# Weight slabs of 1 MB sent singly or in pairs: a transformer layer step on eight cores

## The edit

From the first slab of the up projection (118) to slab 247, two slabs go in one transfer of 2 MB into two neighbouring slots. The ring becomes one tensor, so that a transfer can write two slots. A pair is issued when the two slabs that lay in its slots have been used and the pair two before it has landed, so two pairs are on their way. The first pair, 118 and 119, waits for the landing of slab 115. Both slabs of a pair are signalled by the semaphore of the even slot. Slabs 248 and 249 go as before, once the pair 244 and 245 has landed.

```diff
+PAIRED = range(AT["up", 0], LAST - 1)
...
-        raw = [sb(f"raw{s}", [P, SLAB]) for s in range(RING)]
+        ring = sb("raw", [P, RING, SLAB])
+        raw = [ring[:, s, :] for s in range(RING)]
...
+        def signalled_by(g):
+            return g - g % 2 if g in PAIRED else g
...
+                if g in PAIRED and g % 2:
+                    continue
                 if g >= RING:
-                    sp.wait_ge(slab_used, g - RING + 1)
+                    sp.wait_ge(slab_used, g - RING + 1 + (g in PAIRED))
                 if g >= AHEAD:
-                    sp.wait_ge(raw_full[slot_of(g - AHEAD)], 16 * ((g - AHEAD) // RING + 1))
+                    landed = signalled_by(g - AHEAD + (g in PAIRED and g - AHEAD not in PAIRED))
+                    sp.wait_ge(raw_full[slot_of(landed)], 16 * (landed // RING + 1))
...
-                n = slab_columns(g)
-                sp.dma_start(raw[slot_of(g)][:, 0:n], slabs[g, :, 0:n]).then_inc(raw_full[slot_of(g)], 16)
+                if g in PAIRED:
+                    sp.dma_start(ring[:, slot_of(g):slot_of(g) + 2, :], slabs[g:g + 2].rearrange("s p c -> p s c")
+                                 ).then_inc(raw_full[slot_of(g)], 16)
+                else:
+                    n = slab_columns(g)
+                    sp.dma_start(raw[slot_of(g)][:, 0:n], slabs[g, :, 0:n]).then_inc(raw_full[slot_of(g)], 16)
...
             def slab_here(g):
                 if g != LAST:
-                    pe.wait_ge(raw_full[slot_of(g)], 16 * (g // RING + 1))
+                    at = signalled_by(g)
+                    pe.wait_ge(raw_full[slot_of(at)], 16 * (at // RING + 1))
                 return raw[slot_of(g)]
```

## The program it belongs to

```python
def conv_ffn(h, buf, w_up, conv_w, conv_b, w_down):
    z = h @ w_up                                  # 2048 x 11264
    a, v = z[..., :D_FF], z[..., D_FF:]
    ext = jnp.concatenate([buf.astype(a.dtype), a], axis=1)
    conv = conv_b
    for k in range(CONV_W):
        conv = conv + conv_w[k] * ext[:, k:k + T]
    hid = jax.nn.silu(conv) * v
    return hid @ w_down, ext[:, -(CONV_W - 1):]   # 5632 x 2048

# in the layer, and behind it
x = x + merged @ w_o
f, new_conv = conv_ffn(rmsnorm(x, norm_ffn_g), conv_buf, w_up, conv_w, conv_b, w_down)
x = x + f
y = rmsnorm(x, norm_final_g)
```

## The kernel as it stood

| | before |
|---|---|
| time, median of 3 runs | 808.82 us |
| the profiled execution's own time | 815.86 us |
| its span, slowest core (core 3) | 814.0 us |
| spans of the 8 cores | 807.4 to 814.0 us |
| PE busy | 644.9 us (79%) |
| ACT, DVE, POOL busy | 85.8, 66.9, 59.8 us |
| queue q1, which brings the slabs | 265.29 MB, 97.2% of 16 engines' span |
| read from HBM | 267.20 MB, 329 GB/s over the span |
| PE in the up projection (`ps<-raw,h`) | 176.4 us busy, 72.7 us idle before it, 68.3 of it ended by a slab's landing |
| PE in the down projection (`ps<-raw,hid`) | 86.3 us busy, 47.1 us idle before it, 46.9 of it ended by a slab's landing |
| chain that ended last | DMA 86%, PE 13% |

### Its profile

One profiled execution on the slowest core, in us unless ns is written; L12 is line 12 of the kernel. 1 busy time (PEld: TensorE's weight loads), 2 busy tenths in 40 slices (PEclk: granted clock), 3 DMA queues, 4 the chain that ended last, 5 costly groups with the idle time before them and its releaser, 6 DMA issues.

```text
span 814.0 us, 8372 instructions; the slowest of 8 cores (807.4 to 814.0 us)
## 1 busy us (share of the span) xinstructions
PE 644.9 (79%) x3395; PEld 284.7 (35%) x3395; DVE 66.9 (8%) x179; ACT 85.8 (11%) x178; POOL 59.8 (7%) x164
## 2 busy tenths in 40 slices
PE   5798988899999998887888776767767766667564
PEld 4464333334443362244322222222212223334342
DVE  2514100100110000000000000000000000000000
ACT  2001112022222110000110100000000001000000
POOL 1000100030000000000011011111011110000000
PEclk9998999999999988888888999999999999999999
DMA  8999999999999999999999999999999999999995
GB/s 263 331 317 331 340 333 337 341 337 338 332 334 334 326 336 340 333 339 336 336 339 335 337 338 339 337 338 334 341 330 339 331 339 338 341 349 328 335 335 175
DMA packets 39091, 268.41 MB, mean 330 GB/s; under 512 B 4867, under 2 KB 6093, under 8 KB 7181
## 3 DMA queue, kind: packets, MB, share of 16 engines
q1 hardware_dynamic: 38282, 265.29, 97.2%
q0 software_dynamic: 288, 2.36, 0.8%
q10 hardware_dynamic: 484, 0.23, 0.1%
HBM read 267.20 MB, written 0.65 MB: 329 GB/s over the span
## 4 chain that ended last, share of the span: by engine, by line
DMA 86%; PE 13%; issue 0%; ACT 0%; SPq 0%; DVE 0%; DVEq 0%
DMA raw<-in_slabs 86%; PE ps L931 12%; PE ps L1188 0%; ACT z_sb L496 0%; PE ps L1159 0%; PE ps L1154 0%; SPq L353 0%; SPq L347 0%; DVEq L168 0%; PE ps L1112 0%; DVE x L922 0%; ACT token_sums L685 0%; DVE token_sums L916 0%; ACT z_cos L681 0%; DVE token_sums L919 0%
## 5 line engine op out<-in xcount | busy, mean ns | idle before, releaser
L931 PE MATMUL ps<-raw,h 128*42 128x512 f32 x704 | 176.4, 622 | 72.7 <-DMA raw<-in_slabs 68.3
L931 PE MATMUL ps<-raw,h_own 128*42 128x512 f32 (+1 forms) x512 | 119.4, 598 | 6.7 <-DMA raw<-in_slabs 5.7
L931 PE MATMUL ps<-raw,hid 128*42 128x256 f32 x704 | 86.3, 386 | 47.1 <-DMA raw<-in_slabs 46.9
L931 PEld LDWEIGHTS ps<-raw,h 128*42 128x42 f32 x704 | 44.6, 120 | 184.1 <-issue 149.9
L931 PEld LDWEIGHTS ps<-raw,hid 128*42 128x42 f32 x704 | 49.8, 119 | 82.5 <-issue 62.4
L496 ACT ACTIVATE z_sb<-ps,rstd_rows 106x512 f32<-106x512 f32 (+1 forms) x38 | 26.1, 687 | 320.0 <-PE ps L931 320.0
L931 PEld LDWEIGHTS ps<-both_groups,z_sb 106*128 106x128 f32 (+1 forms) x352 | 44.6, 199 | 32.8 <-issue 32.7
L931 PEld LDWEIGHTS ps<-raw,h_own 128*42 128x42 f32 (+1 forms) x512 | 29.4, 119 | 67.9 <-issue 66.6
L931 PE MATMUL ps<-both_groups,z_sb 106*128 106x42 f32 (+1 forms) x352 | 49.5, 293 | 0.0
L931 PE MATMUL ps<-h,raw 128*128 128x264 f32 (+1 forms) x160 | 38.9, 446 | 10.0 <-DMA raw<-in_slabs 10.0
L931 PE MATMUL ps<-raw,merged 128*42 128x256 f32 x256 | 36.9, 438 | 10.2 <-DMA raw<-in_slabs 10.2
(11 more groups left out here) (199 smaller groups left out, 321.1 us busy)
## 6 DMA issues: line engine op xcount, KB each, us to landing
raw<-in_slabs SPq DMA_DIRECT2D x248, 1024.0 KB, 12.5
xT<-in_x_all SPq DMA_DIRECT2D x4, 528.0 KB, 12.8
raw<-in_slabs SPq DMA_DIRECT2D x3, 512.0 KB, 10.6
cst<-in_consts SPq DMA_DIRECT2D x1, 418.0 KB, 16.2
x<-in_x_tok SPq DMA_DIRECT2D x2, 168.0 KB
out_y<-x ACTq DMA_DIRECT2D x2, 84.0 KB
out_y<-x SPq DMA_DIRECT2D x2, 84.0 KB
out_pool<-pool_state SPq DMA_DIRECT2D x1, 120.0 KB
```

Source lines behind the costliest of these rows:

```text
L931: return nc.tensor.matmul(out, lhs, rhs, start=start, stop=stop, skip_group_check=True)
```

## Forecast, written ahead of the run

The prediction took the kernel to be bound by the stream of weights where the change acts. To 808.8 us it added 1.2 us at the end and took off 0.4 us for fewer completions and issues: 809.6 us, range 806.5 to 812.5.

## On the chip

The edit hardly moved the run time (+0.41%).

| | before | after |
|---|---|---|
| time, median of 7 runs each, side by side | 809.33 us | 812.70 us |
| ratio, 95% interval | | 1.0041 (1.0030 to 1.0052) |
| the profiled execution's own time | 815.86 us | 811.94 us |
| its span, slowest core | 814.0 us | 809.9 us |
| queue q1: packets | 38,282 | 37,242 |

The change makes the kernel 0.41% slower, about 3.3 us. The two profiled executions stand the other way round, because the one of before was 6.5 us longer than its median; so the traces are read for what happens in a stretch, and the difference comes from the timed runs. Medians are of all runs; the ratios leave disturbed ones out.

A forecast was written before the change was run, and what follows sets the result against it.

The forecast's parts named there:

- the loss would show at the end: End of the stream: slabs 246 and 247 come together at about 801.5 us, so four slabs of work stand in a row.
- that term: End of the stream: four slabs of PE work end at 809.0 us against 807.8, adding 1.2 us.
- PE works about 4 us on a pair and waits for 6.2: Where pairs run: PE gets slabs two at a time; nobody pays for that wait but the end.
- 2 MB on the way are cover enough: Middle of the stream: 2 MB cover 6.2 us against an issue gap below 0.1 us; engines stay full, cost unchanged.
- the way to a larger loss: Paired stream: uneven engines run dry with one pair behind them, 0.1 us a pair, 6 us; slower by over 0.2%: 0.35.
- fewer completions would give back 0.4 us: Paired stream: half as many completions and issues over 400 us save 0.4 us, an estimate no row prices.
- The other side: Transfer ends: 0.05 us held per transfer, 65 fewer give back 3.2 us, about 806.8 us; faster by over 0.2%: 0.20.
- the centre: Whole kernel: the predicted time, 809.6 us; within 0.2% of the kernel before: 0.45.

The follow-up runs named there:

- the run that filled the gaps: Six idle matmuls behind each pair of the down projection but the last, against the kernel after the change; ratio 1.0100 (1.0054 to 1.0147) to the kernel before.

## Review

### Why the prediction was wrong

The main cause of the measured 0.41% is the end of the stream. The last pair hands PE its two slabs together, so four slabs of work stand between its landing and the final norm, and on most cores PE runs part or all of them at a low clock. With single transfers, and PE only waiting for both slabs of a pair, the kernel took 0.28% longer (0.19 to 0.37), 2.3 us of the 3.3. The rest is in part the changeover from single transfers to pairs, where the stream loses 1.2 to 1.7 us, an estimate from the rates in three traces. With only slabs 246 and 247 paired, one transfer of the 65, which has both the changeover and the tail, the kernel took 0.48% longer (0.30 to 0.65).

- **That the loss would show at the end: right.** The forecast had four slabs of work behind the last pair, as the trace after shows in one unbroken run of 64 records.
- **The size of that term: too small, and this is the step that failed.** The forecast took 7.5 us for the four slabs, from rows at full clock. In the trace after they take 8.56 us in the mean of the cores and 9.92 on the worst. From the start of slab 247 to the end of PE's work the kernel before takes 6.5 us in the mean (6.1 to 6.9, traced on another chip), so the mean core loses 2.0 us and the worst 3.4, not 1.2. Where the clock held, the run took 7.1 us, a loss of only 0.6: the queue of four slabs was even priced too high, and what it left out is the clock. The forecast read the lengths of the matmuls but not what their clock depends on. In the last run of four slabs the clock falls from 1.00 to 0.50 on four cores, at a cost of 1.6 to 1.7 us each. On two others it stands at 0.81, at a cost of 1.5 us, and on one of these it falls to 0.50 as well: that is the 9.92. The drop isn't the same on every core: behind a last wait of 3.19 us one held 1.00 and ran its four slabs in 7.11 us, behind 3.04 us another took 8.80. The Trainium skill, "TensorE: Matmul & The Clock Gate", section "HAM oscillation — how this bites in real kernels", describes a kernel whose waits for DMA between bursts send the clock down, so that the next burst starts cold. The traces agree for the fall to 0.50: with the last pair alone, a core waited 4.8 us and then took 9.6 us for 7.1 us of work. What sets the 0.81, which the kernel before has too (cores 2 and 3 from 300 to 400 us), isn't shown.
- **That PE works about 4 us on a pair and waits for 6.2: misread.** In the traces 6.2 us is the time from one pair to the next, and the waits of the slowest core are 2.1 us in the mean and up to 3.6. With single slabs they are 1.1 us in the mean, up to 2.5, and twice as many. The mean granted clock of a core from 440 to 790 us, 0.97 to 1.00 before, is 0.86 to 0.91 after.
- **That 2 MB on the way are cover enough, so that the middle of the stream would cost the same: half right.** Once the pairs run, the DMA share is 1.00. But at the changeover two single transfers stood behind the landing that the first pair waits for, the engines had run unevenly, and the share fell to 0.83 on the worst core for 10 us. This is the way to a larger loss that the forecast names, quick engines running dry, and it comes once and not with each pair. From 370 to 410 us the mean rate fell from 338 to 323 GB/s in one pair of traces (1.7 us), and on another chip from 342 to 327 on the four cores that nothing had held up (1.7 us). It fits with the run that kept 64 pairs and sent only the last two slabs singly: there PE lost nothing at the end, and the kernel still took 0.36% longer (0.14 to 0.59), and in a repeat 0.22% (-0.01 to 0.45). Its own dip, 330 GB/s where 340 is usual on that chip, is worth 1.2 us.
- **A slower stream of pairs behind the changeover: not shown.** On one chip the kernel before streamed at 340 to 342 GB/s from 440 to 780 us and the kernel after at 337 to 338 on the cores that nothing had held up. In the two traces of the first table both stream at 337 to 339. The shares of the causes don't simply add up to 0.41%, as the time is that of the latest core, and the intervals are wide.
- **That fewer completions would give back 0.4 us: not seen.** No run shows this term. The queue has 1,040 packets fewer, 16 for each of 65 transfers. In the trace of a kernel with 64 pairs the small packets take 0.5 us of the engines' time from 440 to 780 us, where with single transfers they take 1.0; nothing of it shows in the time.
- **The other side, 806.8 us by 0.05 us for each transfer saved: refuted** by the same 0.5 us for 55 pairs, about 0.01 us each. The Trainium skill, "DMA: Bandwidth & Descriptors", section Bandwidth, lists a higher efficiency for larger single transfers issued from GpSimd (78% at 1 MB, 97% at 16 MB). The stream here, which always has several transfers queued, shows no such gain: on one chip 340 to 342 GB/s with transfers of 1 MB, 337 to 341 with 2 MB.
- **The range:** 806.5 to 812.5 us, measured 812.7. Half a microsecond of this is the kernel before, which took 809.3 us beside it and not 808.8. The change was put at 0.8 us and measured at 3.3. With the measured tail of 2.0 to 3.4 us in place of 1.2, and 1.2 to 1.7 us for the changeover, the centre would have stood 2 to 4 us higher.

What else slows the kernel with 64 pairs, whose measured 1 to 5 us are only in part the 1.2 us of its changeover, stays open. A changeover that keeps more on its way, or a deeper queue of pairs, wasn't tried. That the low clock, and not only the queue, costs time rests on the lengths of the runs and the spans of the cores in the traces; the run that filled the gaps took too much PE time to price it.

### What to carry to other kernels

This stream, whose engines were full, gained nothing from larger transfers, and its consumer paid for the coarser landings at the end: keep the last transfers small even where the others are large. Where the size or the order of transfers changes, count what is still on its way at each landing that an issue waits for: here the one place with two single slabs behind it ran the quick engines dry. When an edit makes an engine's waits fewer and longer, price the work behind each wait at the clock that it will have then, and take the worst core, not the mean. And look at the share and the bandwidth in short stretches, where the schedule changes above all: over 100 us the dip shows as a share of 0.98.

### What the runs showed of the hardware

- One wait of 3.5 to 5.1 us, in a stream whose cores had a mean clock of 0.91 to 1.00, was enough for the next 7.1 us of matmuls to take 8.5 to 10.0 us, on all eight cores.
- In the last run of four slabs of the kernel after, the granted clock fell from 1.00 to 0.50 on four cores that had waited 2.4 to 3.0 us, and held at 1.00 on two that had waited 3.2 us. Runs that it slowed took 8.7 to 8.8 us for 7.1 us of work.
- On cores 4 and 5 of the same execution the clock stood at 0.81 while cores 6 and 7 ran at 1.00 or 0.50: the 64 records took 8.61 us on core 4.
- When slab 115 landed on core 2, the bytes of 117.5 slabs had arrived. With two single transfers behind it the DMA share was 0.83 for 10 us.
- The bandwidth at a DMA share of 1.00 varied from 337 to 342 GB/s between executions with single transfers, and between groups of cores of one execution: 338 GB/s on cores 4 to 7 and 340 to 341 on cores 0 to 3 in one run with pairs.
- A clock of 0.81 from 100 to 200 us, where PE has no idle time, was followed by a loss in the core's DMA stream 100 us later (317 GB/s, share 0.93), and its span came out 5 to 9 us longer than those of the six cores whose clock held there.
